# Dilated attention: the end of unit n - 2 between the second and third head's scores of unit n

## What was changed

In TensorE's program alone the scores of a unit are issued in two halves, and the output of unit n - 2 (transposes and value products) is issued between them. No other engine's program is touched, and neither banks nor buffers are changed.

```diff
-        def scores(n):
+        def scores(n, half):
             g, qb = LUNITS[n]
             nk = qb * P + P
-            if qb == 0:
+            if qb == 0 and half == 0:
                 for i in range(4):
                     e.wait_ge(*od_dv.at("rope", 6 * g + i))
-            for i in range(4):
+            for i in (2 * half, 2 * half + 1):
...
                 if i < 16:
-                    scores(i)
+                    scores(i, 0)
                 if i > 1:
                     out(i - 2)
+                if i < 16:
+                    scores(i, 1)
```

## The program it belongs to

```python
DL_PAIRS = ((128, 1), (512, 4), (2048, 16))
s = jnp.einsum('bhrnqd,bhrnkd->bhrnqk', qp, kw).astype(jnp.float32)
...
s = jnp.where(valid, s, -jnp.inf)
m = jnp.max(s, axis=-1, keepdims=True)
e = jnp.exp(s - m)
den = jnp.sum(e, axis=-1)
o = jnp.einsum('bhrnqk,bhrnkd->bhrnqd', e.astype(v.dtype), vw) / den[..., None].astype(v.dtype)
lse = m[..., 0] + jnp.log(den)
```

## The kernel as it stood

| | |
|---|---|
| time, median of 3 | 4320.65 us (4315.81 to 4328.14) |
| profiled execution: time, span | 4309.05 us, 4307.2 us |
| busy share of the span: TensorE, VectorE, ScalarE | 88%, 49%, 35% |
| chain that ended last: TensorE, VectorE, ScalarE | 75%, 11%, 7% |
| scores of the 16 units (L3165) | 3526.3 to 3793.0 us |
| 3700 to 3750 us: TensorE busy, VectorE busy, ScalarE busy | 38.37, 25.66, 18.00 us |
| granted clock of TensorE in 50 us stretches, 3550 to 3800 us | 0.89, 0.90, 0.80, 0.83, 0.80 |

### Its profile

The page is one execution under the profiler, slowest core; times in us unless marked ns, Lnnn a source line. Parts: engine busy times, 40 slices in busy tenths (PEclk is TensorE's granted clock), DMA queues, the critical chain, the costliest instruction groups (busy, mean ns, idle before and its releaser), DMA issues.

```text
span 4307.2 us, 59602 instructions
## 1 busy us (share of the span) xinstructions
PE 3782.8 (88%) x24624; PEld 2893.0 (67%) x24624; DVE 2117.0 (49%) x3456; ACT 1502.1 (35%) x2684; POOL 161.9 (4%) x408
## 2 busy tenths in 40 slices
PE   7888879999995886888668999787999998889999
PEld 4744467778883566778537888475788675567886
DVE  3354544333447562666254455644544554445445
ACT  4333433122224562333143333332433333334333
POOL 0000000000000010333100000000000000000000
PEclk9999989999997987999889999795999999889999
DMA  4111112332111555566512222020122221012221
GB/s 178 40 59 52 37 49 88 127 118 88 69 50 60 167 149 148 141 155 160 154 39 78 88 108 98 30 81 25 69 98 96 81 86 40 30 54 88 100 96 59
DMA packets 295293, 380.57 MB, mean 88 GB/s; under 512 B 240496, under 2 KB 243440, under 8 KB 260336
## 3 DMA queue, kind: packets, MB, share of 16 engines
q1 hardware_dynamic: 281648, 330.88, 23.7%
q10 hardware_dynamic: 13376, 45.87, 2.9%
HBM read 331.61 MB, written 45.11 MB: 87 GB/s over the span
## 4 chain that ended last, share of the span: by engine, by line
PE 75%; DVE 11%; ACT 7%; issue 3%; DMA 3%; POOL 1%; SPq 1%; ACTq 0%; DVEq 0%; POOLq 0%
PE ps L254 17%; PE ps L255 17%; PE ps L256 17%; PE ps L328 4%; PE ps L721 2%; PE ps L702 2%; PE ps L1200 1%; PE ps L1202 1%; PE ps L1201 1%; DVE mx L1453 1%; ACT whi L239 1%; DVE nsm L794 1%; PE ps L1757 1%; DVE xml L1458 1%; PE ps L3189 1%
## 5 line engine op out<-in xcount | busy, mean ns | idle before, releaser
L246 DVE TENSOR_TENSOR wlo<-panel,whi 128x1024 fp32r<-128x1024 f32 (+1 forms) x524 | 503.9, 963 | 441.1 <-ACT whi L239 432.5
L239 ACT ACTIVATE whi<-panel 128x1024 fp32r<-128x1024 f32 (+1 forms) x524 | 442.1, 844 | 664.0 <-PE ps L256 627.8
L254 PE MATMUL ps<-xh,whi 128*128 128x512 f32 x1184 | 482.2, 407 | 37.4 <-DVE xl L2371 23.1
L254 PE MATMUL ps<-dh,whi 128*128 128x512 f32 (+1 forms) x1280 | 474.6, 371 | 0.0
L255 PE MATMUL ps<-dh,wlo 128*128 128x512 f32 (+1 forms) x1280 | 472.3, 369 | 0.0
L256 PE MATMUL ps<-dl,whi 128*128 128x512 f32 (+1 forms) x1280 | 470.5, 368 | 0.0
L255 PE MATMUL ps<-xh,wlo 128*128 128x512 f32 x1184 | 467.8, 395 | 0.0
L256 PE MATMUL ps<-xl,whi 128*128 128x512 f32 x1184 | 466.2, 394 | 0.0
L254 PE MATMUL ps<-hh,whi 128*128 128x512 f32 (+1 forms) x960 | 352.4, 367 | 26.3 <-DVE hl L448 26.2
L255 PE MATMUL ps<-hh,wlo 128*128 128x512 f32 (+1 forms) x960 | 339.8, 354 | 0.0
L256 PE MATMUL ps<-hl,whi 128*128 128x512 f32 (+1 forms) x960 | 339.2, 353 | 0.0
(11 more groups left out here) (448 smaller groups left out, 5952.4 us busy)
## 6 DMA issues: line engine op xcount, KB each, us to landing
panel<-in_w SPq DMA_DIRECT2D x248, 1024.0 KB, 4.8
ld<-s_fe ACTq DMA_DIRECT2D x16, 1024.0 KB, 7.3
s_fe<-x SPq DMA_DIRECT2D x37, 256.0 KB, 2.7
ld<-s_fe ACTq DMA_DIRECT2D x24, 256.0 KB, 4.6
ld<-s_fe ACTq DMA_DIRECT2D x8, 768.0 KB, 6.5
vv<-s_fe ACTq DMA_DIRECT2D x24, 256.0 KB, 6.8
s_fe<-x SPq DMA_DIRECT2D x40, 128.0 KB, 2.3
s_ys<-yy SPq DMA_DIRECT2D x16, 256.0 KB, 3.0
```

The source lines that it names most:

```text
L239: e.activation(unit(u)[0][:, 0:kc, :], w, ACT.Copy).then_inc(*w_hi.up(u))
L246: e.tensor_tensor(lo[:, 0:kc, :], w, hi[:, 0:kc, :].bitcast(F32), SUB).then_inc(*w_lo.up(u))
L254: e.matmul(out, hi[:, k, :], xh, start=k == 0, stop=False)
```

## Forecast, written ahead of the run

TensorE was taken to set the attention stage's pace. About 23 us from middle units, less up to 1 us at units 11 and 12 and 3 us at the tail, gave 19 us; 1 us for clock: 4301 us, 8 in 10 within 4290 to 4314.

## Timing with the edit

Change in run time: -0.49%.

The changed kernel takes 4298.26 us (median of 6 runs, 4289.60 to 4304.23), against 4317.89 us before (median of 6, 4313.49 to 4328.14): a ratio of 0.9951, 95% interval 0.9934 to 0.9967. That is 19.6 us saved by the medians. A second comparison, on another occasion, gave 0.9964 (0.9952 to 0.9976).

The account below looks back on a forecast made before the run.

Parts of the forecast that it names:

- its wait at the third head: Attention stage: TensorE waits there for VectorE, 34.9 us in 14 waits; older transposes and value products can fill it.
- the copies of the transposed probabilities: ScalarE, middle units: copies stand behind the exponentials; unit 7 still saves some 3.5 us, unit 8 only 0.3 us.
- The sum of 23 us for the units in the middle: Units 2 to 10 and 13: one-block-wide units save 0.3 us each, the others 2.5 to 3.5 us, about 23 us.
- The clock at 1 us: Attention stage: fewer gaps may keep TensorE's clock up more often, at 0.80 to 0.90 there; 1 us added to the saving.
- Units 11 and 12 together at nothing or 1 us lost: Unit 12 waits for a rotation VectorE does after unit 11's later evictions; both give nothing or lose 1 us.
- The tail (units 14 and 15 and all behind them) at 3 us lost: Stage end: unit 15's last evictions come some 5 us later, after unit 13's products; part was slack, about 3 us lost.
- The strongest way to the other side: VectorE some 3 us later in each of 14 units, TensorE waiting; with the tail about 4325 us; slower given 0.06.

## Review

### Why the prediction was right in its time, and where its steps were off

The prediction was 4301 us, 19 to 20 us saved; measured were 4298.26 us and 19.6 us by the medians, and 16.3 us in a second comparison.

The main cause of the gain: in the middle units (2 to 10 and 13) the transposes and value products of unit n - 2 run while VectorE has yet to evict the first two heads of unit n, so TensorE no longer stands still for it in one piece. In these units this took 24.0 us off (103.8 to 79.9 us). With the idle stretches filled by unused matmuls in both orders, so that the clock stays up in both, the new order still took 16.5 us off these units. So about two thirds are shorter waits and 7 us (9 in a repeat of the changed kernel) are the clock. Over the whole stage, losses elsewhere included, the change brought 13.6 and 15.5 us, and 8.9 us with both orders filled: 5 to 7 us came by way of the clock.

Step by step:

- That TensorE sets the pace and its wait at the third head can be overlapped: right. The waits for VectorE at the scores fell from 41.4 us in 16 times to 7.1 us in 3 over the stage.
- That the copies of the transposed probabilities stand behind ScalarE's exponentials and eat part of this: right. Waits for those copies rose from 15.4 to 34.6 us. The shown idle time of the ten middle units fell from 37.9 to 27.1 us. By an estimate from the rows of the scores some 4 us more were hidden inside these rows: at the high clock the last two heads of a 512-key unit took 1.72 us where they had to wait for two evictions in turn, and 1.13 us where both banks were free; for 384, 256 and 128 keys it was 1.37 and 0.92, 1.03 and 0.70, 0.68 and 0.49 us.
- The sum of 23 us for the units in the middle: it was 24.0. This rests on the old rows for durations, which mix both levels of the clock, and so holds part of the clock's effect without naming it. Single units were off either way: a unit of 512 keys gained 5.5 us instead of 3.5, and unit 4, of 128 keys, lost 2.6 us where 0.3 us of gain was forecast, because a new wait of 3.48 us stands in it, behind which the clock was low and its value products took 3.28 us instead of 1.77.
- The clock at 1 us: mis-sized. It was 5 to 7 us of the change (13.6 and 15.5 us for the stage, less the 8.9 us that are left between the two orders when both are filled). How much of the stage hangs on it is shown by the kernel in the old order whose waits were only filled with unused matmuls: the clock rose from 0.84 to 0.96, the stage fell by 27.1 us and the kernel by 34 us, with no wait shortened. The Trainium skill, page "TensorE: Matmul & The Clock Gate", section "HAM oscillation — how this bites in real kernels", describes such a kernel: waits for transfers between its bursts of matmuls return the array to the low clock, and every next burst starts slow. The trace here, with waits for VectorE, agrees in part: in unit 7, behind a wait of 3.50 us, eight transposes took 1.97 us, and 1.09 us where the wait was filled; but not every wait had this effect, as behind 2.67 us in unit 4 the transposes ran at the high clock.
- Units 11 and 12 together at nothing or 1 us lost: too little. TensorE waited 6.3 us for the rotation ahead of unit 12, and not 2.3, because VectorE, which works in order, came to it only behind the late evictions of unit 11. Unit 12 lost 4.7 us and unit 11 gained 1.4: 3.3 us net.
- The tail (units 14 and 15 and all behind them) at 3 us lost: it lost 7.0. The prediction had the late evictions of unit 15 right; the division of unit 14's probabilities stands behind them on VectorE, and TensorE waited 5.42 us for it. With units 11, 12, 14 and 15 alone in the new order the tail lost 2.3 us; with units 2 to 10 and 13 alone it lost 4.9. So the greater part comes from unit 13, as the rows have it: its split leaves VectorE late for unit 14 right behind it, where in that last kernel TensorE's wait at the third head rose from 0.71 to 2.60 us and the rows behind it ran at the low clock. The prediction counted unit 13's gain in full and did not see that its 5.2 us are nearly all paid back.

The sum did not hold in the stage, where 19 to 20 us were forecast and 13.6 and 15.5 us came. The middle units gave what the sum had for them and the clock together (23 and 1 us; 24.0 measured), and the losses were about 10 us instead of 3 to 4. That the first medians show 19.6 us all the same is luck, as far as the runs tell: some 6 us of it have no counterpart in the one stage that the change touches, and by the second medians, 16.3 us, the forecast of the saving is some 3 us too high.

The strongest way to the other side, VectorE some 3 us behind in every unit and TensorE waiting for it, did come about, but only where an attention step follows another with no projection tile between: at unit 12 and in the tail. Everywhere else a projection tile of 5.6 us or more stands behind the unit, and no wait of TensorE for VectorE shows behind it.

### What to carry to other kernels

When an engine waits for an eviction, work that is ready from an older unit can stand in the wait, but ask what the engine behind the eviction does next: where no long work follows, its delay comes back as a wait of the next step. A wait of TensorE costs more than its length, since the matmuls behind it may run at the low clock, so count the rows behind a wait at both levels. It pays to test a stage by filling its waits with unused matmuls: it tells what the clock alone costs, and done in both orders it parts the clock's share of a change from the rest.

### What the runs showed of the hardware

- 64 unused matmul records of 30.9 us in all, put where TensorE stood idle, made the kernel 34 us faster (4314.92 to 4280.87 us); the granted clock of the stage went from 0.84 to 0.96.
- The first two heads' scores, eight transposes and the value products of unit 7 took 1.13, 1.97 and 2.00 us with a wait of 3.50 us behind the first of these, and 1.13, 1.09 and 1.12 us at the high clock. In the changed order a wait of 2.14 us stands ahead of these products, and they took 1.12 us; in unit 3 of the same trace, behind the same wait of 2.14 us, they took 1.43 us and the scores after them 2.08 instead of 1.13 us.
- The length of a wait alone did not tell the clock behind it. In the kernel before, the third head of units 4 and 8 waited 2.67 us both times; the transposes behind it ran at a granted clock of 1.00 in unit 4 (eight in 1.09 us) and of 0.50 in unit 8 (twelve in 2.92 us).
